# One encoder block in split fp32 on one core: five orders of work changed (last SwiGLU block, B's taps, casts around the first exp, squares in q, V by halves)

## The chip, the cores and the metric

One core of one Trainium2 chip; no other core takes part. The metric is the device time of the kernel in microseconds, the median of several executions. All times below are microseconds unless they say ns.

## The reference, cut to what matters

One layer for x of 256 tokens x 2048, everything in fp32:

```python
h = h + 0.5 * rms_norm(swiglu(rms_norm(h), w1, w3, w2))     # swiglu: (silu(u@w1) * (u@w3)) @ w2, d_ff 5632
proj = rms_norm(h) @ w_in            # pool channels | z | x, B, C | dt | gates a, b
y_a = pool_mixer(p_in) @ w_pool_out  # trailing means over 2/4/8/16 tokens, a linear map per group
xbc = silu(causal_depthwise_conv(xbc, conv_w, conv_b))      # 4 taps; 4096 x, 1024 B, 1024 C channels
y_b = ssd_mixer(z, xbc, dt) @ w_ssd_out                     # 64 heads in 8 groups, silu(z) gate, norm
h = h + rms_norm((sigmoid(g_a) * y_a + sigmoid(g_b) * y_b) @ w_mix_out)
h = h + rms_norm(cross_attention(rms_norm(h), rms_norm(mem)))   # 4 heads of 128, 256 memory tokens
h = h + 0.5 * rms_norm(swiglu(rms_norm(h), ...))            # a second FFN
```

## The kernel before, in words

**Weights in chunks.** All products of weights run as a row of jobs, each with 512 output columns; a job is a number of chunks of 256 x 512 weights (512 KB). The plan at the top numbers the jobs: 11 pairs of gate and up (8 chunks each) and 4 of down (22) for an FFN; pin0 to pin3, dt, pw0 to pw3 and B0; 4 pairs of gate_a and pool_out; C0, B1, C1; 8 pairs of x and z, here called rounds 0 to 7; 4 gate_b, 4 ssd_out (16 chunks), 4 mix_out; k, q, v, attend (no weights), 4 xo (2 chunks); and the second FFN. In total 953 chunks.

**One chunk on four engines.** SP loads it into one of four raw buffers, once DVE is through with the chunk four before (L368). ACT copies it to wh, its high part (L879); for that the chunk four before must have been used. DVE subtracts, wl = raw - wh, its low part (L1262). TensorE then does three products for each piece (low x high, high x high, high x low; L538 to L540 with tokens as rows, 12 matmuls of 512 columns a chunk; L556 to L559 with features as rows, 24 of 256 columns). ACT and DVE run three chunks ahead (AHEAD): at position c of their program, `advance()` handles chunk c + 3, and `to(n)` advances up to position n. Everything else that ACT and DVE do is written by hand between these calls, and each engine executes in the order written. A job's result goes to one of two halves of PSUM (J), turns to the other job after it, and is claimed again when its evacuation is counted. Transposes and small products use another area (A).

**FFN.** Gate's result goes through SiLU on ACT (L961), up's through a product on DVE (`hid`, L1400); in the next pair, after its third chunk, TensorE transposes the block (turn_hidden, L603; turn, L573), ACT copies the high half (hidden_high), DVE subtracts the low half (hidden_low, L1388). For the last of the 11 blocks TensorE does this between the last up job and down's first chunk. Down's jobs run in a loop of two passes of two jobs (L635, L990, L1411); down's last two chunks of each job need the last block.

**Conv.** `conv` (L1469) multiplies a job's result by rbc into x_in or bc_in (L1474), makes tap 0 with four instructions (L1483) and the other three taps with four each (L1487), and has an advance after each of these three, but for B0, where it has none and stands before the gate_a loop. ACT's SiLU follows (conv_silu, L1056). In the x/z rounds conv runs while z is computed; after z's fifth chunk TensorE waits for xc_silu and transposes xc (L757):

```python
to(c0 + CD, i, per)                        # DVE, group(): casts up to z's third chunk
conv(("x", 0), xc, 0, i, per, M)
to(c0 + CD + 4, i, per)
...
to(c0 + CD, i, per)                        # ACT, group()
act.wait_ge(seg_ready, lin(1, i, 1))
nc.scalar.activation(E[:], E[:], ACT.Exp).then_inc(exp_ready, 1)
to(c0 + CD + 4, i, per)
conv_silu(("x", 0), xc[:], xc_silu, i)
```

So ACT's exp of the decays (L1124, 128 x 3072) stands ahead of the cast of z's fourth chunk in every round.

**Attention.** After the last mix_out job, DVE updates the residual (L1310), and ACT squares it for the next norm (res_square, L933) in two halves, during k; q is the job that uses the normed stream. The maxima, exp and scaling of the scores lie in v. After v, ACT copies V in two column halves (L1224, L1225), TensorE multiplies it with the probabilities (attend, L848), head by head over both halves of the memory tokens; each pair of heads is split into oh (L1228) and ol (L1780), and xo starts with the first pair.

GpSimd only issues small loads: one gain row for a job, and csb, the decays of a round, 2 x 512 KB.

Of the kernel before, what the change touches and what calls it, by code (L numbers as in the profile page):

```python
# [19 lines left out]
ALU = mybir.AluOpType  # L20
# [6 lines left out]
P = 128  # L27
# [14 lines left out]
def hybrid_block(nc, x, mem, ffn1_pre_g, ffn1_w1, ffn1_w3, ffn1_w2, ffn1_post_g, mix_pre_g, w_in, b_gate,  # L42
# [119 lines left out]
    with ExitStack() as ctx:  # L162
# [107 lines left out]
        def sem(name):  # L270
            return ctx.enter_context(nc.semaphore(name))
# [57 lines left out]
        probs_scaled = sem("probs_scaled")  # L329
        v_moved = sem("v_moved")  # L330
# [180 lines left out]
        def _(pe):  # L511
# [31 lines left out]

            def feature_chunks(name, xh, xl, ks, last_k, i=None, per=0, before=None):
# [57 lines left out]
            def ffn(f):  # L602
# [30 lines left out]
                turn_hidden(NP - 1)  # L633

                with pe.Fori(0, NJ // 2) as i:  # L635
                    chunk[0] = first(("down", f, 0))
                    for o in range(2):
                        claim(("down", f, o), i)
                        token_chunks(("down", f, o), hidh, hidl, range(CF - 2), CF - 1, i, 2 * CF)
                        pe.wait_ge(t_moved[0], use(0, ("hidden", f, NP - 1)))  # L640
                        token_chunks(("down", f, o), hidh, hidl, range(CF - 2, CF), CF - 1, i, 2 * CF)
# [197 lines left out]
            token_chunks("v", memh, meml, range(7, CD), CD - 1)  # L839
            claim("attend")  # L840
            pe.wait_ge(v_moved, 1)
            for mt in range(T):
                pe.wait_ge(t_moved[mt], use(mt, f"probT{mt}"))
            for h in range(X_HEADS):
                if h == X_HEADS // 2:
                    pe.wait_ge(evacuated[slot("v")], moved("v"))
                for mt in range(T):
                    mm = nc.tensor.matmul(feat(slot("attend"))[:, h], V[:, mt, h * P:(h + 1) * P], probT[:, mt, h],  # L848
                                          start=(mt == 0), stop=(mt == T - 1), skip_group_check=True)
                if h % 2 == 1:  # L850
                    mm.then_inc(attended, 1)
# [13 lines left out]
        def _(act):  # L865
# [85 lines left out]
            def ffn(f):  # L951
# [35 lines left out]
                d0 = first(("down", f, 0))  # L987

                if f == 0:
                    with act.Fori(0, NJ // 2) as i:  # L990
                        at_chunk[0] = d0
                        for o in range(2):
                            to(d0 + (o + 1) * CF, i, 2 * CF)
                            done(i, 2 * CF)

                            before = names[number(("down", f, o)) - 1]
                            act.wait_ge(evacuated[slot(before)], i + moved(before))
                            for t in range(T):
                                sq = nc.scalar.activation(A[:, 1, t], tok(slot(("down", f, o)))[:, t], ACT.Square,
                                                          accum_out=ssq_job[:, t, bass.ds(i * 2 + o, 1)])  # L1000
                            sq.then_inc(job_squares, 1)
                    at_chunk[0] = end(("down", f, NJ - 1))
# [63 lines left out]
            at_chunk[0] = first("C0")  # L1066
            conv_silu("B0", bT[:], bc_silu)
# [36 lines left out]
            def group(i=None):  # L1104
# [17 lines left out]
                to(c0 + CD, i, per)  # L1122
# [81 lines left out]
            pre_high(2, 3)  # L1204
            to(end("q"))
# [37 lines left out]
        def _(dve):  # L1243
# [137 lines left out]
            def ffn(f):  # L1381
# [25 lines left out]
                at_chunk[0] = first(("down", f, 0))  # L1407
                hidden_low(None, NP - 1)
                d0 = first(("down", f, 0))
                if f == 0:  # L1410
                    with dve.Fori(0, NJ // 2) as i:  # L1411
                        at_chunk[0] = d0
                        for o in range(2):
                            to(d0 + (o + 1) * CF, i, 2 * CF)
                            gained(("down", f, o), i * 2 + (o + 1), i, bass.ds(i * (2 * NCOL) + o * NCOL, NCOL))
# [53 lines left out]
            def conv(name, dst, blk, i=None, per=0, blk_per=0, pause=True):  # L1469

                done(i, per)
                nb = CONV // P
                o = x_in if blk_per else bc_in
                nc.vector.tensor_tensor(o[:], feat(slot(name)), rbc[:].unsqueeze(1).to_broadcast([P, M, S]),  # L1474
                                        ALU.mult).then_inc(evacuated[slot(name)], 1)
                dve.wait_ge(evacuated[slot(name)], lin(moved(name), i, 1))

# [6 lines left out]
                link(l)  # L1484
                for sh in range(1, TAPS):
# [7 lines left out]
                    if pause:  # L1493
                        advance(i, per)

# [58 lines left out]
            conv("B0", bT, INNER // P, pause=False)  # L1554
# [24 lines left out]
            at_chunk[0] = first("C0")  # L1579
            to(end("C0"))  # L1580
# [178 lines left out]
            pre_low(2, 3)  # L1759
            to(first("v") + 1)  # L1760
# [68 lines left out]
```

## Time and profile before

| | us |
|---|---|
| median of 3 runs | 2795.21 (2794.64 to 2795.24) |
| the profiled execution | 2792.92 |
| its span in the profile | 2791.3 |
| TensorE busy | 2749.3 |
| DVE busy | 1583.8 |
| ACT busy | 1292.5 |
| GpSimd busy | 35.3 |

The span runs from the first to the last instruction of the program in one profiled execution; that execution's own time is 1.6 us more, for what lies around it. Busy times are of each engine alone and overlap. DMA moved 522.90 MB, 187 GB/s over the span. The mean granted clock of TensorE over the span was 0.994 of full speed.

### The profile page before, as it was taken

The page shows a single profiled execution, that of the slowest core. Times are in us where ns is not written, and L with a number is a line of the kernel's source. Part 1 is how long each engine was busy: PE and PEld are TensorE (multiplying, and loading weights), DVE is VectorE, ACT ScalarE, POOL GpSimd, SP SyncE. Part 2 cuts the span into 40 slices and gives each one's busy share as a digit, 9 for nine tenths or more (in the row PEclk, how much of TensorE's full clock was granted, in tenths as well). Part 3 has the DMA queues.
Part 4 walks back from the last instruction along what each step waited for, and adds up shares of the span by engine and source line. Part 5 has one row for each costly group of instructions (what it writes and reads, how often), then busy time and mean ns, then how long its engine had stood idle before and what let it go on. Part 6 is the DMA issues. An engine that isn't in the chain of part 4 may idle for free.

```text
span 2791.3 us, 39604 instructions
## 1 busy us (share of the span) xinstructions
PE 2749.3 (98%) x14270; PEld 2364.1 (85%) x14270; DVE 1583.8 (57%) x1783; ACT 1292.5 (46%) x1424; POOL 35.3 (1%) x59
## 2 busy tenths in 40 slices
PE   8999999999999999999999999999999999999998
PEld 7888888888799889989999888888978888888886
DVE  5454544444577555787787765555564545454444
ACT  5444444444454444455555553454554444444443
POOL 0000000000000000000000000000000000000000
PEclk9999999999999999999999999999999999999999
DMA  7666666666566666565565666565556666666664
GB/s 226 187 187 193 188 190 187 194 196 198 160 183 185 202 200 182 165 189 182 176 191 175 178 198 193 187 226 173 162 174 189 189 188 188 189 188 194 197 195 150
DMA packets 268276, 522.90 MB, mean 187 GB/s; under 512 B 18496, under 2 KB 18880, under 8 KB 267936
## 3 DMA queue, kind: packets, MB, share of 16 engines
q1 hardware_dynamic: 263104, 504.07, 59.5%
q0 software_dynamic: 5056, 17.68, 2.1%
q8 instruction: 56, 0.92, 0.1%
q14 instruction: 28, 0.23, 0.0%
q10 hardware_dynamic: 32, 0.01, 0.0%
HBM read 519.53 MB, written 2.16 MB: 187 GB/s over the span
## 4 chain that ended last, share of the span: by engine, by line
PE 96%; DVE 2%; issue 1%; DMA 1%; ACT 0%; DVEq 0%; SPq 0%
PE J L538 26%; PE J L540 26%; PE J L539 26%; PE J L556 5%; PE J L558 5%; PE J L559 5%; PE A L573 2%; DVE wl L1262 1%; PE A L768 1%; PE A L767 1%; PE A L766 0%; DMA raw<-in_w_in_dram 0%; DVE res L1310 0%; PE A L757 0%; DMA res<-in_x_dram 0%
## 5 line engine op out<-in xcount | busy, mean ns | idle before, releaser
L1262 DVE TENSOR_TENSOR wl<-raw,wh 128x1024 fp32r<-128x1024 f32 x950 | 1158.5, 1224 | 1002.7 <-ACT wh L879 995.4
L879 ACT ACTIVATE wh<-raw 128x1024 fp32r<-128x1024 f32 x950 | 1004.7, 1060 | 1240.3 <-PE J L540 1003.4
L538 PE MATMUL J<-wh,ul 128*128 128x512 f32 x2048 | 802.9, 392 | 6.1 <-DVE wl L1262 3.8
L540 PE MATMUL J<-wl,uh 128*128 128x512 f32 x2048 | 799.1, 390 | 0.0
L539 PE MATMUL J<-wh,uh 128*128 128x512 f32 x2048 | 798.7, 390 | 0.0
L538 PEld LDWEIGHTS J<-wh,ul 128*128 128x128 f32 x2048 | 385.6, 188 | 86.7 <-issue 3.7
L540 PEld LDWEIGHTS J<-wl,uh 128*128 128x128 f32 x2048 | 385.5, 188 | 80.7
L539 PEld LDWEIGHTS J<-wh,uh 128*128 128x128 f32 x2048 | 385.9, 188 | 78.5
L556 PE MATMUL J<-ul,wh 128*128 128x256 f32 x1088 | 310.0, 285 | 0.9 <-DVE ul L1343 0.9
L559 PE MATMUL J<-uh,wl 128*128 128x256 f32 x1088 | 307.9, 283 | 0.0
L558 PE MATMUL J<-uh,wh 128*128 128x256 f32 x1088 | 307.8, 283 | 0.0
L538 PE MATMUL J<-wh,hidl 128*128 128x512 f32 x704 | 274.0, 389 | 0.0
L540 PE MATMUL J<-wl,hidh 128*128 128x512 f32 x704 | 273.9, 389 | 0.0
L539 PE MATMUL J<-wh,hidh 128*128 128x512 f32 x704 | 273.9, 389 | 0.0
L556 PEld LDWEIGHTS J<-ul,wh 128*128 128x128 f32 x1088 | 208.7, 192 | 1.6 <-DVE ul L1343 1.3
L558 PEld LDWEIGHTS J<-uh,wh 128*128 128x128 f32 x1088 | 208.8, 192 | 0.1
L559 PEld LDWEIGHTS J<-uh,wl 128*128 128x128 f32 x1088 | 208.7, 192 | 0.0
L540 PEld LDWEIGHTS J<-wl,hidh 128*128 128x128 f32 x704 | 132.2, 188 | 27.5
L539 PEld LDWEIGHTS J<-wh,hidh 128*128 128x128 f32 x704 | 132.2, 188 | 27.4
L538 PEld LDWEIGHTS J<-wh,hidl 128*128 128x128 f32 x704 | 132.2, 188 | 27.3
L538 PE MATMUL J<-wh,ynl 128*128 128x512 f32 x256 | 99.9, 390 | 0.0
L540 PE MATMUL J<-wl,ynh 128*128 128x512 f32 x256 | 99.6, 389 | 0.0
(242 smaller groups left out, 1896.2 us busy)
## 6 DMA issues: line engine op xcount, KB each, us to landing
raw<-in_ffn_w_dram SPq DMA_DIRECT2D x528, 512.0 KB, 4.4
raw<-in_w_in_dram SPq DMA_DIRECT2D x257, 512.0 KB, 3.7
raw<-in_w_ssd_out_dram SPq DMA_DIRECT2D x64, 512.0 KB, 3.7
raw<-in_w_pool_out_dram SPq DMA_DIRECT2D x32, 512.0 KB, 4.3
raw<-in_w_mix_out_dram SPq DMA_DIRECT2D x32, 512.0 KB, 4.5
csb<-cs_dram POOLq DMA_DIRECT2D x16, 512.0 KB, 7.3
raw<-in_pool_w_dram SPq DMA_DIRECT2D x8, 512.0 KB, 5.2
raw<-in_w_k_dram SPq DMA_DIRECT2D x8, 512.0 KB, 3.7
```

Of the source, the lines that this page charges most:

```text
L538: nc.tensor.matmul(o[:, t], b, wh[:, r, kk], start=(k == 0 and kk == 0), stop=False)
L539: nc.tensor.matmul(o[:, t], a, wh[:, r, kk], start=False, stop=False)
L540: mm = nc.tensor.matmul(o[:, t], a, wl[:, r, kk], start=False, stop=(k == last_k and kk == CK - 1))
L556: nc.tensor.matmul(o[:, m], h, b, start=(k == 0 and kk == 0 and m % 2 == 0), stop=False, skip_group_check=True)
L558: nc.tensor.matmul(o[:, m], h, a, start=False, stop=False, skip_group_check=True)
L559: mm = nc.tensor.matmul(o[:, m], l, a, start=False, stop=(k == last_k and kk == CK - 1), skip_group_check=True)
L573: tr = nc.tensor.transpose(o[:, m, t * P:(t + 1) * P], src[:, t, m * P:(m + 1) * P], ident[:])
L767: nc.tensor.matmul(A[:, 1, 1, c], E[:, h, P:2 * P], Xdt[:, 0, c], start=True, stop=False)
L768: mm = nc.tensor.matmul(A[:, 1, 1, c], E[:, h, 2 * P:3 * P], Xdt[:, 1, c], start=False, stop=True)
L879: nc.scalar.activation(wh[:, r], raw[:, r], ACT.Copy).then_inc(high, 1)
L1262: nc.vector.tensor_tensor(wl[:, r], raw[:, r], wh[:, r].bitcast(F32), ALU.subtract).then_inc(low, 1)
```

## The change

1. **Last block.** TensorE transposes the last block after the second chunk of down job 0; ACT and DVE make its halves two chunks later in their program. The first two down jobs are written out, and the loop runs once.
2. **B's taps.** `conv` is divided into conv_in (the product with rbc) and conv_taps. B0's taps stand at the start of the C job instead of ahead of the gate_a loop; ACT's SiLU of B stands five chunks later.
3. **Casts.** In every conv the three casts stand after the product, after tap 0 and after tap 2. Before the first exp ACT makes one more cast.
4. **Squares.** ACT's two squares of the residual and its root, and DVE's part of them, move from k to q.
5. **V.** v's last chunk is computed token half by token half, V is copied by token halves, and attend runs over all heads for one half of the memory tokens, then for the other.

```diff
+            def last_by_half(name, xh, xl, k, half):
...
+                for t in range(T):
+                    for kk in range(CK):
...
+                    mm.then_inc(half if t == 0 else used, 1)
...
-                turn_hidden(NP - 1)
-
-                with pe.Fori(0, NJ // 2) as i:
+                def down_pair(i=None):
                     chunk[0] = first(("down", f, 0))
                     for o in range(2):
-                        claim(("down", f, o), i)
-                        token_chunks(("down", f, o), hidh, hidl, range(CF - 2), CF - 1, i, 2 * CF)
+                        name = ("down", f, o)
+                        claim(name, i)
+                        token_chunks(name, hidh, hidl, range(2), CF - 1, i, 2 * CF)
+                        if i is None and o == 0:
+                            turn_hidden(NP - 1)
+                        token_chunks(name, hidh, hidl, range(2, CF - 2), CF - 1, i, 2 * CF)
                         pe.wait_ge(t_moved[0], use(0, ("hidden", f, NP - 1)))
...
+                down_pair()
+                with pe.Fori(1, NJ // 2) as i:
+                    down_pair(i)
...
-            token_chunks("v", memh, meml, range(7, CD), CD - 1)
+            last_by_half("v", memh, meml, CD - 1, v_half)
             claim("attend")
-            pe.wait_ge(v_moved, 1)
...
-            for h in range(X_HEADS):
-                if h == X_HEADS // 2:
-                    pe.wait_ge(evacuated[slot("v")], moved("v"))
-                for mt in range(T):
+            for mt in range(T):
+                pe.wait_ge(v_moved, mt + 1)
+                for h in range(X_HEADS):
                     mm = nc.tensor.matmul(feat(slot("attend"))[:, h], V[:, mt, h * P:(h + 1) * P], probT[:, mt, h],
-                                          start=(mt == 0), stop=(mt == T - 1), skip_group_check=True)
-                if h % 2 == 1:
-                    mm.then_inc(attended, 1)
+                                          start=(mt == 0 and h % 2 == 0), stop=(mt == T - 1), skip_group_check=True)
+                    if mt == T - 1 and h % 2 == 1:
+                        mm.then_inc(attended, 1)
...
-                at_chunk[0] = first(("down", f, 0))
+                d0 = first(("down", f, 0))
+                at_chunk[0] = d0
+                to(d0 + 2)
                 hidden_high(None, NP - 1)
                 fetch_root(1 + f)
...
             at_chunk[0] = first("C0")
+            to(first("C0") + 5)
             conv_silu("B0", bT[:], bc_silu)
...
-                to(c0 + CD, i, per)
+                to(c0 + CD + (1 if i is None else 0), i, per)
                 act.wait_ge(seg_ready, lin(1, i, 1))
                 nc.scalar.activation(E[:], E[:], ACT.Exp).then_inc(exp_ready, 1)
...
-            advance()
-            for t in range(T):
-                advance()
-                res_square(2, t)
-            next_root()
             to(first("k") + 7)
...
             pre_high(2, 3)
+            for t in range(T):
+                to(end("k") + 4 + 2 * t)
+                res_square(2, t)
+            next_root()
...
+            act.wait_ge(v_half, 1)
+            nc.scalar.activation(V[:, 0], tok(slot("v"))[:, 0], ACT.Copy).then_inc(v_moved, 1)
             done()
-
-            nc.scalar.activation(V[:, :, 0:2 * P], tok(slot("v"))[:, :, 0:2 * P], ACT.Copy).then_inc(v_moved, 1)
-            nc.scalar.activation(V[:, :, 2 * P:], tok(slot("v"))[:, :, 2 * P:], ACT.Copy).then_inc(evacuated[slot("v")], 1)
+            nc.scalar.activation(V[:, 1], tok(slot("v"))[:, 1], ACT.Copy).then_inc(v_moved, 1)
...
-                at_chunk[0] = first(("down", f, 0))
+                d0 = first(("down", f, 0))
+                at_chunk[0] = d0
+                to(d0 + 2)
                 hidden_low(None, NP - 1)
...
-            def conv(name, dst, blk, i=None, per=0, blk_per=0, pause=True):
+            def conv_in(name, i=None, per=0):
...
+            def conv_taps(name, dst, blk, i=None, per=0, blk_per=0):
...
                 link(l)
+                advance(i, per)
                 for sh in range(1, TAPS):
...
-                    if pause:
+                    if sh == 2:
                         advance(i, per)
+
+            def conv(name, dst, blk, i=None, per=0, blk_per=0):
+
+                conv_in(name, i, per)
+                advance(i, per)
+                conv_taps(name, dst, blk, i, per, blk_per)
...
-            conv("B0", bT, INNER // P, pause=False)
+            conv_in("B0")
             pool_mixed(3)
...
             at_chunk[0] = first("C0")
+            conv_taps("B0", bT, INNER // P)
             to(end("C0"))
...
-            pre_root(2)
-            link(nc.vector.reciprocal(sr_u, ss))
-            nc.vector.tensor_scalar(sr_q, sr_u, float(P) ** -0.5, None, ALU.mult).then_inc(normed, 1)
             to(first("k") + 7)
...
             pre_low(2, 3)
+            to(end("k") + 6)
+            pre_root(2)
+            link(nc.vector.reciprocal(sr_u, ss))
+            nc.vector.tensor_scalar(sr_q, sr_u, float(P) ** -0.5, None, ALU.mult).then_inc(normed, 1)
```

## Rows read from the trace of the kernel before

**Rows 1.** page: busy time by engine; shares of the chain

```profile
PE 2749.3 (98%) x14270; PEld 2364.1 (85%) x14270; DVE 1583.8 (57%) x1783; ACT 1292.5 (46%) x1424; POOL 35.3 (1%) x59
...
PE 96%; DVE 2%; issue 1%; DMA 1%; ACT 0%; DVEq 0%; SPq 0%
```

**Rows 2.** TensorE timeline, last block of FFN 0: start, us, what [idle before]

```profile
505.81 1.09 PE L573 MATMUL A<-ident,hid 128*128 128x128 f32 x8 [1.59 <-DVE hid L1400]
```

**Rows 3.** timeline of DVE, then TensorE, first gate_a job

```profile
900.32 1.38 DVE L1483 TENSOR_SCALAR bT<-bc_in,cols 128x256 f32<-128x256 f32 x4
901.74 5.07 DVE L1487 SCALAR_TENSOR_TENSOR bT<-bc_in,cols,bT 128x255 f32<-128x255 f32 x12
...
908.09 0.47 PE L538 MATMUL J<-wh,ul 128*128 128x512 f32 x1 [1.95 <-DVE wl L1262]
```

**Rows 4.** windows: length, busy time (instructions) by engine, granted clock, DMA share, GB/s

```profile
909.50:912.90 3.40, 3.40 (x9) 2.66 (x9) 3.40 (x5) 0.53 (x1) 0.00 (x0) 0.50 0.81 288
...
1933.00:1938.50 5.50, 5.50 (x48) 5.50 (x47) 5.43 (x8) 1.78 (x2) 0.00 (x0) 1.00 0.40 122
1948.50:1954.00 5.50, 5.47 (x26) 5.50 (x27) 3.29 (x3) 1.20 (x2) 0.00 (x0) 0.50 0.77 235
```

**Rows 5.** timeline of ACT, then TensorE, z of round 0

```profile
1182.01 2.78 ACT L1124 ACTIVATE E<-E 128x3072 f32<-128x3072 f32 x1 [5.04 <-DVE E L1662]
1184.69 2.93 ACT L879 ACTIVATE wh<-raw 128x1024 fp32r<-128x1024 f32 x3
...
1193.07 1.06 ACT L1056 ACTIVATE xc<-xc 128x1024 f32<-128x1024 f32 x1 [0.51 <-DVE xc L1487]
...
1188.78 0.47 PE L538 MATMUL J<-wh,ul 128*128 128x512 f32 x1 [1.89 <-DVE wl L1262]
...
1195.95 1.03 PE L757 MATMUL A<-ident,xc 128*128 128x128 f32 x8
```

**Rows 6.** timeline of round 3; xc transposes of rounds 1, 7 (chain)

```profile
1338.86 2.78 ACT L1124 ACTIVATE E<-E 128x3072 f32<-128x3072 f32 x1 [0.94 <-DVE E L1662]
...
1341.54 1.99 ACT L879 ACTIVATE wh<-raw 128x1024 fp32r<-128x1024 f32 x2
...
1350.45 1.06 ACT L1056 ACTIVATE xc<-xc 128x1024 f32<-128x1024 f32 x1 [1.47 <-DVE xc L1487]
...
1339.88 1.21 DVE L1474 TENSOR_TENSOR x_in<-J,rbc 128x1024 f32<-128x1024 f32 x1
1341.37 1.38 DVE L1483 TENSOR_SCALAR xc<-x_in,cols 128x256 f32<-128x256 f32 x4 [0.28 <-DVE x_in L1474]
...
1347.62 1.23 DVE L1262 TENSOR_TENSOR wl<-raw,wh 128x1024 fp32r<-128x1024 f32 x1
1348.76 1.66 DVE L1487 SCALAR_TENSOR_TENSOR xc<-x_in,cols,xc 128x253 f32<-128x253 f32 x4
...
1351.89 1.04 PE L757 MATMUL A<-ident,xc 128*128 128x128 f32 x8
...
1248.12 0.88 PE A L757 x8
...
1559.98 0.87 PE A L757 x8
```

**Rows 7.** timeline of ACT, DVE, TensorE in k

```profile
1941.57 1.92 ACT L933 ACTIVATE F<-res 128x2048 f32<-128x2048 f32 x1 [6.74 <-DVE res L1310]
...
1947.16 4.62 DVE L1262 TENSOR_TENSOR wl<-raw,wh 128x1024 fp32r<-128x1024 f32 x4
...
1948.53 0.55 PE L556 MATMUL J<-meml,wh 128*128 128x256 f32 x1 [3.34 <-DVE wl L1262]
```

**Rows 8.** timeline of TensorE, DVE, TensorE around attend

```profile
2014.06 3.69 PE L848 MATMUL J<-probT,V 128*128 128x256 f32 x16 [0.73 <-issue]
...
2016.69 0.69 DVE L1780 TENSOR_TENSOR ol<-J,oh 128x512 fp32r<-128x512 f32 x1 [2.79 <-ACT oh L1228]
...
2017.44 0.54 PE L538 MATMUL J<-wh,ol 128*128 128x512 f32 x1
```

More of the change, by code:

```diff
@@ L329, in hybrid_block @@
         probs_scaled = sem("probs_scaled")
+        v_half = sem("v_half")
         v_moved = sem("v_moved")
@@ L542, in token_chunks @@
                     mm.then_inc(used, 1)
+            def last_by_half(name, xh, xl, k, half):
+                o = tok(slot(name))
+                r = take()
+                for t in range(T):
+                    for kk in range(CK):
+                        a, b = xh[:, k * CK + kk, t * P:(t + 1) * P], xl[:, k * CK + kk, t * P:(t + 1) * P]
+                        nc.tensor.matmul(o[:, t], b, wh[:, r, kk], start=False, stop=False)
+                        nc.tensor.matmul(o[:, t], a, wh[:, r, kk], start=False, stop=False)
+                        mm = nc.tensor.matmul(o[:, t], a, wl[:, r, kk], start=False, stop=(kk == CK - 1))
+                    mm.then_inc(half if t == 0 else used, 1)
             def feature_chunks(name, xh, xl, ks, last_k, i=None, per=0, before=None):
@@ L632, in ffn @@
                     pair(j)
-                turn_hidden(NP - 1)
-                with pe.Fori(0, NJ // 2) as i:
+                def down_pair(i=None):
                     chunk[0] = first(("down", f, 0))
                     for o in range(2):
-                        claim(("down", f, o), i)
-                        token_chunks(("down", f, o), hidh, hidl, range(CF - 2), CF - 1, i, 2 * CF)
+                        name = ("down", f, o)
[4 more added lines that the diff above has]
+                        token_chunks(name, hidh, hidl, range(2, CF - 2), CF - 1, i, 2 * CF)
                         pe.wait_ge(t_moved[0], use(0, ("hidden", f, NP - 1)))
-                        token_chunks(("down", f, o), hidh, hidl, range(CF - 2, CF), CF - 1, i, 2 * CF)
+                        token_chunks(name, hidh, hidl, range(CF - 2, CF), CF - 1, i, 2 * CF)
+                down_pair()
+                with pe.Fori(1, NJ // 2) as i:
+                    down_pair(i)
                 chunk[0] = end(("down", f, NJ - 1))
@@ L983, in ffn, with down_pair @@
                     pair(j)
-                at_chunk[0] = first(("down", f, 0))
+                d0 = first(("down", f, 0))
+                at_chunk[0] = d0
+                to(d0 + 2)
                 hidden_high(None, NP - 1)
                 fetch_root(1 + f)
-                d0 = first(("down", f, 0))
                 if f == 0:
-                    with act.Fori(0, NJ // 2) as i:
-                        at_chunk[0] = d0
+                    def down_pair(i=None):
+                        if i is not None:
+                            at_chunk[0] = d0
                         for o in range(2):
@@ L996, in ffn @@
                             before = names[number(("down", f, o)) - 1]
-                            act.wait_ge(evacuated[slot(before)], i + moved(before))
+                            act.wait_ge(evacuated[slot(before)], lin(moved(before), i, 1))
                             for t in range(T):
+                                col = slice(o, o + 1) if i is None else bass.ds(i * 2 + o, 1)
                                 sq = nc.scalar.activation(A[:, 1, t], tok(slot(("down", f, o)))[:, t], ACT.Square,
-                                                          accum_out=ssq_job[:, t, bass.ds(i * 2 + o, 1)])
+                                                          accum_out=ssq_job[:, t, col])
                             sq.then_inc(job_squares, 1)
+                    down_pair()
+                    with act.Fori(1, NJ // 2) as i:
+                        down_pair(i)
                     at_chunk[0] = end(("down", f, NJ - 1))
@@ L1221, in _ @@
             to(end("v"))
+            act.wait_ge(v_half, 1)
+            nc.scalar.activation(V[:, 0], tok(slot("v"))[:, 0], ACT.Copy).then_inc(v_moved, 1)
             done()
[L1224 to L1225 removed]
+            nc.scalar.activation(V[:, 1], tok(slot("v"))[:, 1], ACT.Copy).then_inc(v_moved, 1)
+            act.wait_ge(v_moved, T)
+            act.sem_inc(evacuated[slot("v")], 1)
             for b in range(2):
@@ L1406, in ffn, with down_pair @@
                     pair(j)
-                at_chunk[0] = first(("down", f, 0))
+                d0 = first(("down", f, 0))
+                at_chunk[0] = d0
+                to(d0 + 2)
                 hidden_low(None, NP - 1)
-                d0 = first(("down", f, 0))
                 if f == 0:
-                    with dve.Fori(0, NJ // 2) as i:
-                        at_chunk[0] = d0
+                    def down_pair(i=None):
+                        if i is not None:
+                            at_chunk[0] = d0
                         for o in range(2):
                             to(d0 + (o + 1) * CF, i, 2 * CF)
-                            gained(("down", f, o), i * 2 + (o + 1), i, bass.ds(i * (2 * NCOL) + o * NCOL, NCOL))
+                            col = slice(o * NCOL, (o + 1) * NCOL) if i is None else bass.ds(i * (2 * NCOL) + o * NCOL, NCOL)
+                            gained(("down", f, o), lin(o + 1, i, 2), i, col)
+                    down_pair()
+                    with dve.Fori(1, NJ // 2) as i:
+                        down_pair(i)
                     at_chunk[0] = end(("down", f, NJ - 1))
@@ L1467, in pool_mixed @@
                 l.then_inc(evacuated[slot(f"pw{g}")], 1)
-            def conv(name, dst, blk, i=None, per=0, blk_per=0, pause=True):
+            def conv_in(name, i=None, per=0):
                 done(i, per)
-                nb = CONV // P
-                o = x_in if blk_per else bc_in
+                o = bc_in if i is None and isinstance(name, str) else x_in
                 nc.vector.tensor_tensor(o[:], feat(slot(name)), rbc[:].unsqueeze(1).to_broadcast([P, M, S]),
@@ L1476, in conv @@
                 dve.wait_ge(evacuated[slot(name)], lin(moved(name), i, 1))
+            def conv_taps(name, dst, blk, i=None, per=0, blk_per=0):
+                nb = CONV // P
+                o = x_in if blk_per else bc_in
                 def col(tap, m):
```

## The prediction

> **What bounds the kernel now.** First the page: TensorE is busy 98% of the span and 96% of the chain of work that ended last [rows 1]. So an edit is worth what it takes from or adds to TensorE's waits; DVE (57%) and ACT count only where a cast of a weight chunk, or a result, reaches TensorE late. Then TensorE's timeline, for every idle stretch that this change touches: before the last block's transposes [rows 2], in the first gate_a job [rows 3], in z of round 0 [rows 5], in k [rows 7], before attend [rows 8]. Then the granted clock around them [rows 4]. Last, because conv is used in all eight x/z rounds and not only where the trace shows a stall, the instructions of one round in which TensorE never waits [rows 6].
>
> The profile puts a matmul's end about 0.16 us past the time at which the next one could start, so an idle time of 1.59 is a delay of about 1.75; I add 0.16 to each.
>
> **The clock.** After idle times of 1.95 and 3.34 the granted clock is 0.50 for the stretches shown, 3.4 and 5.5 us [rows 4]; TensorE started 26 matmuls in 5.5 us there against 48 at full clock. The price of one such drop after a short stall is half of 3.4, 1.7 us; after k's stall it is (48-26) x 0.12 = 2.6. Round 0's idle 1.89 is followed by a drop too (its 1.7 is inside [rows 5]: see below). After the two idle times of 1.59 [rows 2] there is none.
>
> **Part 1, the last block turned inside down job 0 (both FFNs).** TensorE waits 1.59 for the gating product of DVE [rows 2], and the second FFN repeats it at 2539.38 with the same 1.59. With two chunks of down first (their casts are done three ahead), the product is long there, and the transposes cost what they cost now. ACT's high half and DVE's low half come after two more casts, and are needed only at the job's last two chunks. Gain 2 x 1.75 = 3.5. The first pass through two down jobs is now written out ahead of a loop of one: the same casts, squares, row loads and DMAs in the same order, so nothing. Bounds: 0 (another wait at the same place) to 3.5; I take 3.5.
>
> **Part 2, B's taps in the C job.** Today 4 + 12 tap instructions (the 12 alone 5.07 us) stand on DVE ahead of the subtract that gate_a's second chunk needs, and TensorE idles 1.95 [rows 3]. Without them the subtracts of chunks 1 and 2 follow the product with rbc at 900.3, and TensorE wants chunk 1 at 905.98. Gain 2.1 and the clock's 1.7: 3.8. In the C job the same taps stand among casts that lead by three chunks, with one cast after the first tap and one after the third, as C0's own conv has now without a wait of TensorE. ACT's SiLU of B moves behind five casts and is needed two jobs later. Nothing. SP's loads follow the subtracts, so they come earlier, never later. Bounds 2.1 to 3.8.
>
> **Part 3, a cast ahead of the first exp, and conv's new order.** These go together. Old order on DVE: product, tap 0, tap 1, cast, tap 2, cast, tap 3. New: product, cast, tap 0, cast, tap 1, tap 2, cast, tap 3. One subtract more stands ahead of the end of the taps, and the first one needs ACT's high half.
>
> Round 0: ACT now makes that high half ahead of the exp (which waits for DVE until 1182.01), so DVE doesn't wait for it. The stall of 1.89 at 1188.78 and its clock (2.05 + 1.7 = 3.75) go, and TensorE reaches the transposes of xc at 1195.95 - 3.75 = 1192.2 [rows 5]. But these wait for SiLU, and SiLU for the taps, one subtract later: 1193.07 + 1.14 + 1.06 = 1195.27. So a new stall of 3.1 stands where 3.75 was removed: gain 0.7. It is long enough for a clock drop behind it (1.7; nothing or 3.4 are the bounds): net 1.0 lost.
>
> Rounds 1 to 7: here the cast stays behind the exp. In the round shown [rows 6] the product ends at 1341.09, but the high half is the first of two casts that start at 1341.54, after the exp, so it ends at about 1342.6. The subtract then stands where tap 0 stood: tap 0 starts at 1342.6 + 1.14 (1347.62 to 1348.76, the pitch of a subtract) = 1343.75 instead of 1341.37, 2.38 late. From there to tap 3 both orders hold two casts and three taps, so SiLU starts at 1350.45 + 2.38 = 1352.83 and ends at 1353.89. The transposes of xc come at 1351.89 now, with only 0.37 behind SiLU's end; they would start at about 1353.95. **TensorE waits 2.06 more**, and nothing pays it back: chunks up to z's fifth are done by then, TensorE executes in the order written, and ACT and DVE of the next round are paced by TensorE's used chunks. The seven transposes stand in the chain at an even 52 us, from 1248.12 to 1559.98, all with this layout. Loss 7 x 2.06 = 14.4. Bounds per round: 0 (the shift hidden) and 2.4 (the whole shift).
>
> Their clock: the new idle time would read 2.06 - 0.16 = 1.90. Its nearest rows, 1.89 and 1.95, both fell; 1.59 did not. So the bounds are 0 and 7 x 1.7 = 11.9. But the drop does not follow the stall's end at a fixed distance: the slow stretch at 1948.5 has the half clock from the first matmul on, the one at 908.09 only from some 1.4 us later [rows 3, 4]. So whether a stall so close to the edge is caught depends on where it falls, and I take half: 6.0.
>
> The Trainium skill, in "TensorE: Matmul & The Clock Gate", section "What's actually happening", says that the gate runs freely and that one kernel shows different numbers of slow matmuls with its phase. By the nearest rows alone this term would be 11.9, by the page's rule anything from 0 to 11.9.
>
> **Part 4, xattn squares in q.** The two squares need the last res update, so ACT waits 6.74 and holds the cast of k's sixth chunk behind the first; its subtract starts at 1947.16 and TensorE idles 3.34 [rows 7]. Moved, the casts run on: TensorE wants the sixth chunk at 1948.53 - 3.50 = 1945.0; its high half may be made three chunks earlier (24 matmuls x 0.12 = 2.9 each, so from 1936.4), and its subtract follows the updates, which end at 1941.57, at 1942.8. Gain 3.3 + 2.6 = 5.9. In q, the squares (1.92 and a readout each) and the root stand one by one among casts that lead by three chunks of 2.9, and the scale is first needed by the maxima in v. Nothing. If that cover were gone they would cost their 4 us. Bounds 3.3 to 6.1.
>
> **Part 5, V by token halves.** TensorE idles 0.73 for V's first copy [rows 8]. By halves, attend starts about 0.8 earlier. But its first heads are complete after 12 of 16 matmuls, not 8: attended at 2013.2 + 0.75 x 3.38 = 2015.7, as now (2014.06 + 1.69 = 2015.75). The low half of o follows as now and ends at 2017.38; xo starts at 2017.44 now. So xo starts when it does now: 0, bounds 0 and 0.7.
>
> The Trainium skill, "Perfetto Trace Analysis", section "Optimizing Scalar/DVE Operations", says that breaking up instructions of ACT or DVE that cause bubbles may let work end sooner. By it this part would give the 0.7 and the sum would be 0.7 lower.
>
> **Sum.** Gains 3.5 + 3.8 + 0.7 + 5.9 + 0 = 13.9. Losses 14.4 + 1.7 + 6.0 = 22.1. Net 8.2 slower. The profiled execution took 2792.92 (span 2791.3), so 2801.1 for such a one; the median of the runs is 2.3 above it, 2795.21, and I predict 2803.4. A measurement of this kernel tells about 0.2%, 5.6 us, from no change.
>
> **Rivals.** (a) The stalls come, the clock hardly falls: every idle time stays on the side of the 1.59s. Net 14.4 - 13.9 = 0.5, with some drops up to 5.6: 2795.7 to 2800.8, no change. For it: 1.90 is a small step from 1.59. Against: 1.89 and 1.95 fell. (b) Faster: conv's shift does not reach TensorE. Its place is the transposes of xc in rounds 1 to 7; it decides if SiLU ends less than 0.37 later than now, as if the high half were there when the product ends and the extra subtract found idle time. Then only the gains stand, with round 0's whole 3.75: 13.9 + 3.05 = 17.0, giving 2778.2. Against: ACT's order in these rounds is unchanged, and DVE's instructions stand nearly end to end from 1341.37 on. (c) All stalls catch the clock, round 0 twice: 14.4 + 3.4 + 11.9 - 13.9 = 15.8, giving 2811.0.
>
> **How the numbers follow.** The forecast, with (c) as its far end, 0.68, from 2801 to 2811; (a) 0.20; (b) 0.12. Faster 0.12, same 0.20, slower 0.68. The range leaves (b) out: down to (a) with Part 4's or Part 2's clock kept as well, 2794; up to (c) and 1 for what the shifts are rounded by, 2812. Forecast's own range 2800.8 to 2812.
>
> **What would show it.** Right: TensorE's waits for transposes of xc by ACT's SiLU, eight of them, about 1.9 idle each and 2.9 in round 0; stretches of half clock behind some; DVE's first subtract in conv waiting for the cast behind the exp; none of the old idle times at the last block's turn, in gate_a's first job, at z's fourth chunk and in k; attend about 0.8 earlier and xo not. Wrong: transposes of xc without a wait, a new wait in the C job or in q, or rounds still 52 us apart.

## The result, and the profile after

The changed kernel took 2799.81 us (median of 13 runs, 2798.04 to 2802.07), the kernel before 2794.00 in as many runs beside it (2791.20 to 2795.78). The ratio is 1.0022, with a 95% interval of 1.0014 to 1.003: 5.8 us slower, forecast 8.2. The interval leaves out "no change", but the step is only about the 5.6 us that the prediction took for the least that a measurement can tell. The profiled execution has a span of 2798.4, against 2791.3.

First come TensorE's waits, as in the list of who waited for whom (engine, line, what for: us in total, times, longest):

```profile
PE A L777 <- ACT xc L1081: 17.0, 8, 3.0
PE A L586 <- issue: 8.8, 2, 5.0
PE A L586 <- DMA res<-in_x_dram: 7.4, 2, 6.3
PE J L539 <- DVE ul L1370: 1.2, 1, 1.2
PE J L539 <- issue: 1.1, 1, 1.1
PE J L569 <- DVE ul L1370: 0.9, 1, 0.9
PE J L539 <- DVE ol L1827: 0.5, 1, 0.5
```

The first line did not exist before: eight waits of the transposes of xc for ACT's SiLU. The waits for the gating product [rows 2], for gate_a's second chunk [rows 3], for z's fourth chunk in round 0 [rows 5] and for k's sixth chunk [rows 7] are gone. The last line took the place of the wait ahead of attend [rows 8].

Round 3 in the timeline of ACT, then DVE, then TensorE (start, us; in brackets the idle time before), which answers to [rows 6]:

```profile
1341.18 2.78 ACT L1150 ACTIVATE E<-E 128x3072 f32<-128x3072 f32 x1 [0.95 <-DVE E L1708]
1343.86 1.99 ACT L897 ACTIVATE wh<-raw 128x1024 fp32r<-128x1024 f32 x2
...
1355.15 1.06 ACT L1081 ACTIVATE xc<-xc 128x1024 f32<-128x1024 f32 x1 [3.83 <-DVE xc L1526]
...
1342.21 1.21 DVE L1507 TENSOR_TENSOR x_in<-J,rbc 128x1024 f32<-128x1024 f32 x1
1344.93 1.23 DVE L1289 TENSOR_TENSOR wl<-raw,wh 128x1024 fp32r<-128x1024 f32 x1 [1.52 <-ACT wh L897]
1346.08 1.38 DVE L1521 TENSOR_SCALAR xc<-x_in,cols 128x256 f32<-128x256 f32 x4
...
1353.46 1.66 DVE L1526 SCALAR_TENSOR_TENSOR xc<-x_in,cols,xc 128x253 f32<-128x253 f32 x4
...
1356.34 1.09 PE L777 MATMUL A<-ident,xc 128*128 128x128 f32 x8 [1.99 <-ACT xc L1081]
```

DVE stands still for 1.52 behind the product with rbc, because the high half that its subtract needs is made behind the exp. From the product's start to tap 0's it is 3.87 now (1342.21 to 1346.08), 1.49 before; the difference is the 2.38 of the prediction. SiLU starts 12.94 after the product instead of 10.57, and TensorE idles 1.99.

The transposes of xc in the chain of waits, and TensorE's granted clock behind three of them (windows: length, busy time and instructions by engine, then the clock):

```profile
1246.39 1.09 PE A L777 x8
...
1300.56 1.71 PE A L777 x8
...
1356.34 1.09 PE A L777 x8
...
1410.52 1.09 PE A L777 x8
...
1464.70 1.97 PE A L777 x8
...
1520.48 1.09 PE A L777 x8
...
1574.66 1.09 PE A L777 x8
```

```profile
1301.00:1304.00 3.00, 3.00 (x11) 2.61 (x11) 3.00 (x2) 2.32 (x3) 0.00 (x0) 0.50 0.65 178
1356.40:1359.40 3.00, 3.00 (x18) 2.60 (x19) 3.00 (x1) 2.62 (x3) 0.00 (x0) 1.00 0.70 203
1464.80:1467.80 3.00, 3.00 (x12) 2.71 (x13) 3.00 (x1) 2.69 (x3) 0.00 (x0) 0.50 0.68 198
```

The rounds are 54.17 apart (1246.39 to 1300.56) instead of 51.98, and 55.78 where the clock fell (1300.56 to 1356.34, and 1464.70 to 1520.48): 2.2 a round, and 1.6 for each of two drops.

Three more places, all in TensorE's timeline: the last block's transposes inside down job 0, attend, and xo's first matmul.

```profile
510.75 1.03 PE L586 MATMUL A<-ident,hid 128*128 128x128 f32 x8
```

```profile
2022.20 3.69 PE L866 MATMUL J<-probT,V 128*128 128x256 f32 x16
2026.44 0.50 PE L539 MATMUL J<-wh,ol 128*128 128x512 f32 x1 [0.55 <-DVE ol L1827]
```

The first has no idle time before it. Attend has none either, but xo now waits 0.55 for the low half of o.

The lengths of three stages, from the starts of matmuls in both profiled executions: from pin0 to pool_out 0, 168.88 instead of 172.71 (3.8 less); from x of round 1 to gate_b 0 (rounds 1 to 7), 382.45 instead of 363.84 (18.6 more: 7 x 2.2 + 2 x 1.6); from k's start to q's, 24.77 instead of 30.73 (6.0 less).

### The profile page after: what moved, and what is told of

Read it like the earlier page. It is cut to its first block, busy times and chain, and to the rows that moved or that the text cites. A ratio compares the mean times of both kernels' runs of the same rounds, so it can differ in the third digit from the quotient of the medians.

```text
span 2798.4 us, 39290 instructions
## 1 busy us (share of the span) xinstructions
PE 2750.1 (98%) x14270; PEld 2363.5 (84%) x14270; DVE 1583.9 (57%) x1783; ACT 1291.7 (46%) x1424; POOL 35.3 (1%) x59
## 3 DMA queue, kind: packets, MB, share of 16 engines
q8 instruction: 65, 1.06, 0.1%
## 4 chain that ended last, share of the span: by engine, by line
PE 92%; DVE 3%; issue 2%; ACT 1%; DVEq 1%; DMA 0%; SPq 0%; ACTq 0%
PE J L539 25%; PE J L540 25%; PE J L541 25%; PE J L569 5%; PE J L572 5%; PE J L571 5%; PE A L586 1%; DVE xc L1526 1%; ACT wh L897 1%; PE A L788 1%; PE A L787 1%; PE A L786 0%; DVE xc L1521 0%; DVE E L1707 0%; DVE E L1708 0%
```

## The experiments

All timed beside the kernel before on the same chip. The changed kernel was not timed again with them, so a difference from its 2799.81 goes across sessions, in which the kernel before had medians from 2792.53 to 2795.22. "Idle" is that of TensorE's timeline.

**1. The old order of casts in rounds 1 to 7, all else changed.**

```diff
                 conv_in(name, i, per)
-                advance(i, per)
+                if i is None:
+                    advance(i, per)
...
                 link(l)
-                advance(i, per)
+                if i is None:
+                    advance(i, per)
...
-                    if sh == 2:
+                    if sh == 2 or i is not None:
                         advance(i, per)
```

> The changed kernel, but in rounds 1 to 7 conv has the casts of the kernel before again: after taps 1, 2 and 3 instead of after the product, tap 0 and tap 2. Round 0, B, C and all other parts stay changed. Theory (conv's order costs TensorE about 2.15 in each of these rounds): the seven waits for the SiLU of xc vanish, the rounds stand 52.0 apart, and with the two clock drops behind them about 7 x 2.15 + 2 x 1.7 = 18.5 go: 2799.8 - 18.5 = 2781, a ratio of 0.9955 to the kernel before. Round 0 keeps its stall of 3.1. Rival (the rounds' stalls only hold work back that would be waited for a little later anyway, so another wait in the same rounds takes over): at most a few us come back, 2796 to 2800.

2783.41 (5 runs), ratio 0.996 [0.9947, 0.9974]. No wait of TensorE is left in rounds 1 to 7, round 0 keeps its idle 2.99, and the later stages have the lengths of the changed kernel, but for the second FFN, which is 1.4 longer behind the stall of 3.8 that follows xo, where nothing was edited. 16.4 less than the changed kernel: the order of casts in seven rounds is the whole loss and more.

**2. The kernel before with only conv's new order.**

```diff
                 dve.wait_ge(evacuated[slot(name)], lin(moved(name), i, 1))
+                if pause:
+                    advance(i, per)
...
                 link(l)
+                if pause:
+                    advance(i, per)
                 for sh in range(1, TAPS):
...
-                    if pause:
+                    if pause and sh == 2:
                         advance(i, per)
```

> The kernel before, with nothing but conv's new order of casts (after the product, tap 0 and tap 2) in C0, B1, C1 and all eight rounds; B0 and the cast around the exp as before. Theory: in rounds 1 to 7 TensorE waits about 2.15 for the SiLU of xc, 15.1 in sum, and some of these stalls bring a clock drop of 1.7. In round 0 the high half of z's fourth chunk is still behind the exp, so the stall there moves from the fourth chunk to the transposes and grows from 2.05 to about 4.4 (silu at 1195.7). C0, B1 and C1 cost nothing. In sum 17 to 28: 2811 to 2822, a ratio of 1.006 to 1.010. Rival (the loss needs the other four parts, for instance the longer written-out program): the ratio stays within 0.002 of 1.

2819.18 (5 runs), ratio 1.0079 [1.0066, 1.0093]. TensorE's waits, same columns as above:

```profile
PE A L757 <- ACT xc L1056: 17.9, 8, 4.0
...
PE J L538 <- DVE wl L1262: 0.3, 1, 0.3
```

Seven waits of 2.0 and one of 4.0 in round 0; C0, B1 and C1 have none. The loss needs none of the other parts. These are worth some 19 together by the medians (2819 - 2800), some 16 by the ratios (1.0079 against 1.0022).

**3. A cast ahead of the exp in every round.**

```diff
-                to(c0 + CD + (1 if i is None else 0), i, per)
+                to(c0 + CD + 1, i, per)
```

> The changed kernel, but ACT makes one more cast ahead of the exp in every round, not only in round 0. Theory: of the shift of 2.38 about 1.5 is DVE's wait for the cast that stands behind the exp, and only 0.9 the third subtract ahead of the last tap. With the cast ahead, DVE's first subtract follows the product at once, and TensorE's wait for SiLU falls from 2.15 to about 0.6 a round; no stall of that size brings a clock drop. The exp starts 0.4 later (the cast waits for x's last chunk), which nobody waits for. Gain 7 x 1.5 + 3.4 = 14: 2786. Rival (the third subtract is what matters, the wait for the cast is hidden): waits of 1.5 to 2 stay, 2796 to 2800.

2791.65 (11 runs), ratio 0.9993 [0.9984, 1.0002]. The direction was right, the size was not: idle 1.30 a round, a delay of 1.46 and not 0.6. The timeline of ACT, then DVE, in round 3:

```profile
1338.39 1.28 ACT L1150 ACT_TABLE_LOAD   x1
1339.68 2.77 ACT L1150 ACTIVATE E<-E 128x3072 f32<-128x3072 f32 x1
...
1338.75 1.22 DVE L1507 TENSOR_TENSOR x_in<-J,rbc 128x1024 f32<-128x1024 f32 x1
1340.09 1.23 DVE L1289 TENSOR_TENSOR wl<-raw,wh 128x1024 fp32r<-128x1024 f32 x1
1341.23 1.38 DVE L1521 TENSOR_SCALAR xc<-x_in,cols 128x256 f32<-128x256 f32 x4
1343.44 1.23 DVE L1289 TENSOR_TENSOR wl<-raw,wh 128x1024 fp32r<-128x1024 f32 x1 [0.83 <-ACT wh L897]
```

The first subtract runs at once, but the second one waits 0.83 for its high half, which stands behind the exp. The exp starts 0.93 behind the product here and 1.03 ahead of it in the changed kernel, so 1.96 later and not the 0.4 expected. The cast is one reason; the other, which the expectation left out, is ACT's table load of 1.28 for the exp. In the changed kernel it starts at 1338.95 and is over before DVE's E is there; here it stands behind the cast, and the exp starts when it ends. By these rows, without its 1.28 the second subtract's high half would be done at about 1342.1, before tap 0 ends at 1342.61, and the 0.83 would not be there (an estimate, not a run). No clock drop follows any of the seven.

**4. Three casts ahead of the last tap, none of which waits.**

```diff
                 conv_in(name, i, per)
-                advance(i, per)
+                if i is None:
+                    advance(i, per)
...
-                    if sh == 2:
+                    if sh == 2 or (sh == 1 and i is not None):
                         advance(i, per)
```

> The changed kernel, but in rounds 1 to 7 conv's casts stand after tap 0, tap 1 and tap 2: still three ahead of the last tap, but the first one comes when ACT's high half is there. Theory: of the shift of 2.38 this leaves only the third subtract, 1.14, so TensorE waits about 1.14 - 0.37 + 0.1 = 0.9 for SiLU a round, no clock drops: 7 x (2.15 - 0.9) + 3.4 = 12 less than the changed kernel, 2788. Rival (it is the wait for ACT's cast that matters, whatever the number of casts, as the cast put ahead of the exp left 1.46 a round): waits near 2 stay, or all of it goes.

2789.53 (10 runs), ratio 0.9981 [0.9972, 0.9991]. Idle 0.74 a round, a delay of 0.90 with the profile's 0.16. So the shift of 2.38 is 1.14 for the third subtract and 1.24 for the wait, as worked out: 0.90 of TensorE's 2.15 comes from the first, 1.25 from the second.

**5. The transposes of xc after z's sixth chunk.**

```diff
-                token_chunks(("z", 0), uh, ul, range(0, 5), CD - 1, i, per)
+                token_chunks(("z", 0), uh, ul, range(0, 6), CD - 1, i, per)
...
-                token_chunks(("z", 0), uh, ul, range(5, CD), CD - 1, i, per)
+                token_chunks(("z", 0), uh, ul, range(6, CD), CD - 1, i, per)
```

> The changed kernel, but TensorE makes the transposes of xc after z's sixth chunk instead of the fifth, in every round. Theory: one chunk of 2.72 covers the 2.06 by which SiLU is late, so the seven waits go; round 0's 3.1 shrinks to 0.4. The copy of X and the product with dt have some 0.3 left before Y, and the subtract of z's eighth chunk comes just in time (0 to 0.2 a round lost). With three clock drops gone: 15.1 + 2.7 + 5.1 = 22.9, less up to 1.4: 2777 to 2778. Rival (the wait is only pushed on, to w_ready or xdt_ready ahead of Y, since DVE is the one that is late in the whole round): waits of 1 to 2 at Y in every round and 2788 to 2799.

2782.33 (5 runs), ratio 0.9956 [0.9943, 0.997]. The seven waits are gone, in their place 0.13 to 0.15 idle at z's eighth chunk, and the rounds are 52.34 apart, 0.36 more than before. DVE and ACT as a whole were not late: only the place of one use was wrong for the new order. The time is 4.3 to 5.3 above the expected 2777 to 2778, which had up to 1.4 in it for the eighth chunk; the 0.36 make 2.5, and the second FFN is 1.4 longer than in the changed kernel, though nothing was edited there.

**6. Both edits together.**

> The changed kernel with both edits that helped: in rounds 1 to 7 conv's casts after taps 1, 2 and 3, and the transposes of xc after z's sixth chunk in all rounds. The order of casts alone brought the changed kernel to 2783.4, the later transposes alone to 2782.3; in the latter each of rounds 1 to 7 still lost 0.36 at z's eighth chunk, whose subtract stands behind the product with the exp. Theory: with the last tap 2.38 earlier that subtract is early too, so rounds 1 to 7 are 52.0 apart with no wait, 7 x 0.36 = 2.5 below 2782.3: 2779.8, a ratio of 0.995. Round 0 keeps its two small waits of 0.4 and 0.5. Rival (the two edits remove the same stall and nothing adds up): 2782 to 2783.

2779.50 (5 runs), ratio 0.9943 [0.9929, 0.9957]. Rounds 1 to 7 have no wait left. This version beats the kernel before by 16 and the changed one by 20. In round 0 the transposes' stall of 2.97 became one of 0.40 at z's sixth chunk and one of 0.48 at its eighth.

**7. Attend by pairs of heads, on top of 6.**

```diff
-            for mt in range(T):
+            for h0, mt in ((0, 0), (0, 1), (2, 0), (2, 1)):
                 pe.wait_ge(v_moved, mt + 1)
-                for h in range(X_HEADS):
+                for h in range(h0, h0 + 2):
```

> The kernel with the old order of casts in rounds 1 to 7 and the later transposes, and attend now pair of heads by pair of heads: heads 0 and 1 over both halves of the memory tokens, then heads 2 and 3. V is still copied by token halves. Theory (the changed order gained nothing because its first pair is complete only after 12 of 16 matmuls): now it is complete after 8, about 0.85 earlier, the low half of o is there when attend ends, and xo starts 0.6 to 0.8 sooner, with no wait of 0.55 ahead of it: 2779.1. Rival: V's second half is not copied when heads 0 and 1 want it (attend starts 0.1 before that copy does), so the wait of about 0.7 only moves into attend and nothing is gained.

```profile
1999.14 3.69 PE L866 MATMUL J<-probT,V 128*128 128x256 f32 x16
2002.52 0.54 PE L539 MATMUL J<-wh,ol 128*128 128x512 f32 x1
```

From attend's start to xo's it is 3.38 now, with no idle time, where the changed kernel has 4.24. So the copy by token halves is worth 0.86, once attend finishes its first pair early. The times don't resolve that: 2780.57, ratio 0.9948 [0.9935, 0.9962].

**8. Without the V part.** v's last chunk, V's copies and attend as before, one run.

> The changed kernel with v, V and attend as in the kernel before. Theory: attend starts about 0.9 later after a wait of 0.73, and xo's first job starts at the same distance from v's first chunk as in the changed kernel, within 0.1: this part is worth nothing. Rival: xo starts 0.5 to 0.7 later.

```profile
2024.93 3.69 PE L868 MATMUL J<-probT,V 128*128 128x256 f32 x16 [0.78 <-ACT V L1250]
...
2028.31 0.54 PE L539 MATMUL J<-wh,ol 128*128 128x512 f32 x1
```

From ACT's copy of q to xo's first matmul it is 31.14 here and 31.17 in the changed kernel: nothing, as forecast. The single time, 2804.03, tells nothing of this part.

**9. The squares back in k.** ACT's two squares and root stand ahead of k's last casts again, DVE's part ahead of its own.

> The changed kernel with the two squares of the residual and the root back in k, where the kernel before had them. Theory: TensorE again waits about 3.4 for the sixth chunk of k, with half clock after it: the stretch from k's first chunk to q's first is longer by 5.2 (one clock drop) to 6.0 (two). 2805 to 2806. Rival (something else in k and q changed as well): a step smaller than 4.

2805.75 (4 runs), ratio 1.0047 [1.003, 1.0064], with idle 3.35 at k's sixth chunk and one clock drop; k to q is 5.05 longer.

```profile
1961.29 0.39 PE L569 MATMUL J<-meml,wh 128*128 128x256 f32 x1 [3.35 <-DVE wl L1290]
```

**10. B's taps back ahead of the gate_a loop.** conv_taps("B0") stands behind conv_in("B0") again, without casts.

> The changed kernel with B0's taps back ahead of the gate_a loop, without casts between them, as before. Theory: TensorE waits about 2.1 at gate_a's second chunk and most often loses 1.7 of clock behind it: 2802 to 2803.6, with the stretch from B0 to pool_out 0 longer by 2.1 to 3.8. The C job keeps its length, so it hid the taps. Rival (the taps only moved their cost into the C job): the C job is 1 or more shorter than in the changed kernel.

2802.95 (6 runs), ratio 1.0037 [1.0024, 1.0049], 3.1 over the changed kernel. But in the profiled execution the idle time there is 0.57, not 1.95, and there is no clock drop:

```profile
906.04 0.47 PE L539 MATMUL J<-wh,ul 128*128 128x512 f32 x1 [0.57 <-DVE wl L1289]
```

The C job has the length that it has in the changed kernel, so it hid the taps. That the time came out as expected is luck: from pin0 to pool_out 0 this execution takes 169.72, only 0.84 more than the changed kernel, and another 2.1 lies in the second FFN, where nothing was edited. And the stall was not the taps' alone: in this execution ACT did not wait for the landing of the first gate_a chunk, which it did for 3.80 in the kernel before.

**11. The kernel before with the first csb loads later.**

```diff
-            load_csb(0)
             with pool.Fori(0, NJ) as j:
                 load_row(("gate_a", 0), b_gate[0:1, bass.ds(j * NCOL, NCOL)], j)
+            load_csb(0)
```

> The kernel before, with only the first round's csb loads (2 x 512 KB) moved on GpSimd's queue behind the gain rows of the four gate_a jobs; they are needed some 150 us after that. Before, they are issued at 886.7, in the stretch ahead of gate_a's first stall, where ACT waits 3.8 for the landing of the first gate_a chunk. Theory from the changed kernel with B0's taps back (its chunk landed in time in the profiled execution, and the stall was 0.57 instead of 1.95): B's stall has two parents, 16 tap instructions (6.4) and about 1.4 of late landing while csb is loaded. With csb later the stall at gate_a's second chunk is 0.5 to 0.8 and brings no clock drop, so 1.3 to 3.1 less than the kernel before: a ratio of 0.9989 to 0.9995. Rival (the taps alone make the stall, csb has no part in it): the idle time there stays 1.9 to 2.2.

2792.07 (11 runs), ratio 0.9995 [0.9986, 1.0004]: the time can't tell, the trace can.

```profile
910.73 0.47 PE L538 MATMUL J<-wh,ul 128*128 128x512 f32 x1 [0.56 <-DVE wl L1262]
```

The idle time falls from 1.95 to 0.56 without touching a tap, and the half clock behind it is gone; dt to pool_out 0 is 2.96 shorter. That is within the 1.3 to 3.1 expected; the time also holds the clock of other places.

**12. The last block back ahead of down, in both FFNs.**

```diff
-                        if i is None and o == 0:
-                            turn_hidden(NP - 1)
...
+                turn_hidden(NP - 1)
                 down_pair()
...
-                to(d0 + 2)
                 hidden_high(None, NP - 1)
```

> The changed kernel with the last SwiGLU block's transposes ahead of down again, in both FFNs; the first pass through two down jobs stays written out. Theory: TensorE waits 1.59 for the gating product at both places again, 2 x 1.8 = 3.6: 2803.4. If the written-out pass costs something by itself, the sum of both down stages differs from the kernel before by more than 0.2. Rival (the wait comes back only in part because ACT and DVE are less loaded now): less than 1 each.

2807.53 (5 runs, 2802.70 to 2808.16), ratio 1.0047 [1.0033, 1.0061]. The wait list has "DVE hid L1425: 3.2, 2, 1.6" again, and each down stage is 1.8 longer than in the changed kernel. Both are as long as in the kernel before, with one exception: the idle time ahead of the transposes behind the first FFN is 5.00 instead of 5.28, as in every kernel here with the written-out pass. So that pass costs nothing; it may have saved the 0.28, which no run isolates.

The median is 7.7 up, more than the 3.6 of this part, and the trace shows where the rest of the profiled execution's 7.8 lies: 1.9 between pin0 and pool_out 0 and 2.1 in the second FFN, each right behind one of the two long stalls, where nothing was edited. In the 15 us from 2055 on, the mean granted clock is 0.66 here; in the same 15 us of the changed kernel (from 2051 on) it is 0.89.

## Why the prediction was right

**The number.** The forecast was 2803.4, the measured median is 2799.81. 1.2 of the 3.6 between them is that the kernel before has a median of 2794.00 in thirteen runs and not the 2795.21 of the first three; 2.4 is that the loss is 5.8 and not 8.2. As a time it lies 1.0 below the forecast's own range (2800.8 to 2812), inside that of rival (a), where the stalls come and the clock hardly falls (2795.7 to 2800.8); as a loss, 5.8 is just above the 5.6 at which the two meet. So the mechanism was forecast rightly, and the clock, the one term in which the two differ, came out between them.

**The sign and its cause.** Right: "the high half is the first of two casts that start at 1341.54, after the exp" and "TensorE waits 2.06 more" in each of rounds 1 to 7. Measured: 2.15 before the transposes and 2.20 a round; experiments 1, 2 and 4 show the place, its independence of the rest and both halves of the 2.38. 7 x 2.20 = 15.4, forecast 14.4. Most of the 0.1 a round is that a matmul starts some 0.13 behind SiLU's end (1356.34 against 1355.15 + 1.06), where I had put 0.06; so of the 0.37 only 0.24 was slack.

**Part 1.** 2 x 1.8 = 3.6, forecast 3.5. The written-out pass costs nothing, as said; the 0.28 of experiment 12 was not forecast.

**Part 2.** 3.8, forecast 3.8, in this pair of executions. But the reason given, the 16 tap instructions, was only one of two that met in the kernel before. The other is that the first gate_a chunk landed late, with csb's loads on their way: ACT waited 3.80 for it, which I had not read. ACT waits for it in the changed kernel too, and TensorE does not stand still:

```profile
895.83 1.06 ACT L897 ACTIVATE wh<-raw 128x1024 fp32r<-128x1024 f32 x1 [3.65 <-DMA raw<-in_w_in_dram]
```

So taking away either of the two takes at least 1.4 of the idle time, and the clock drop with it. With the taps but without the late landing 0.56 idle is left, a delay of 0.7 (experiments 10 and 11); with the late landing but without the taps, nothing. The move of the taps is worth 3.8 where the landing is late, and 0.8 where it is not.

**Part 3, round 0.** Net 1.0 lost, as forecast (from pool_out 0 to x of round 1, 282.46 instead of 281.46): the old stall of 1.89 with its drop against a new one of 2.97 with its drop.

**The clock term was mis-sized.** "I take half: 6.0" for seven stalls of idle 1.9; measured two drops of 1.6, 3.2. In the six profiled executions with these seven stalls (the changed kernel, and experiments 2, 8, 9, 10 and 12) 11 of 42 were followed by a drop. The nearest rows, 1.89 and 1.95, by which it would have been seven of seven, both had their drop by chance: in experiment 11, which leaves round 0 as it was, the same stall of round 0 (idle 1.88, at 1189.82) has none, as the granted clock of 1.00 in this row of its windows says (columns as above).

```profile
1189.00:1199.00 10.00, 9.18 (x44) 7.52 (x45) 9.97 (x13) 6.34 (x6) 0.00 (x0) 1.00 0.75 228
```

That drops come here and not there, among stalls of 1.98 to 2.01 in one execution, fits what the Trainium skill says in "TensorE: Matmul & The Clock Gate", section "What's actually happening": the gate runs freely, and one kernel shows different numbers of slow matmuls with its phase at the start. No trace here shows the phase itself.

**Part 4.** 6.0, forecast 5.9; experiment 9 gives 5.05 with one drop in place of two.

**Part 5.** Nothing, as forecast, and for the reason given: experiment 8 shows the zero, experiment 7 the 12 of 16 matmuls. The Trainium skill's advice to break up instructions that cause bubbles ("Perfetto Trace Analysis", section "Optimizing Scalar/DVE Operations") gives nothing here by itself, and 0.86 with the consumer reordered as well.

**The sum.** Terms as measured in the traces: 15.4 + 3.2 + 1.0 - 3.6 - 3.8 - 6.0 = 6.2, against 8.2. The spans differ by 7.2, of which 1.2 is there before the first part of the change is reached (up's first chunk starts at 39.24 instead of 38.00). That leaves 5.9; the 0.28 of experiment 12 closes the gap to 6.2.

## What to carry to other kernels

Before a cast, a load or a copy is moved ahead in a helper that a loop uses as well, measure the slack in the loop's passes, not only at the one place where the trace shows a stall: here a shift of 2.38 against 0.24 of slack, seven times, outweighed four stalls that were removed correctly. A step put ahead of a chain on an engine that executes in order costs its own time and the wait for its producer, and the two have to be worked out apart. Look also at what it pushes out of a time in which the engine waited anyway, such as the table load of experiment 3. Where a result is only just late, moving its use by one step of the bound engine can be worth more than making it earlier.

## What had not been expected

- TensorE's clock after a short stall, over all profiled executions of this study. After idle 1.30 (seven stalls, experiment 3) there is never a drop, nor after the eight of 1.59. After idle 1.88 to 1.95 there are two in three, after 1.98 to 2.01 there are 11 in 42, and after the 2.97 to 2.99 of round 0 there are 8 in 8. Each drop in rounds 1 to 7 cost 1.6.
- The long stalls behind the first FFN (idle 5.0 to 5.3) and behind xo (3.8) are followed by stretches at half clock whose length differs from one execution to the next: the stages behind them differ by up to 1.9 and 2.2 between profiled executions in which nothing there was edited. That is as large as several of the terms above, and the reason to compare stages and not spans.
- Two loads of 512 KB for a later stage (csb, issued at 886.7 in the kernel before) go with a late weight chunk. Of the thirteen profiled executions that issue them there, ACT stands idle for 3.3 to 4.6 ahead of the cast of gate_a's first chunk in eleven, for 2.1 in experiment 3 and for 1.82, as ahead of the chunks around it, in experiment 10. In experiment 11, which issues them later, it is 1.82 as well. That they cause the delay rests on this count and on that one execution.
